# The MLP's normalised rows transposed by a DMA instead of by TensorE

**Trace summary.** How to read it: one execution, slowest core, us unless ns; L and a number is a source line. 1 busy time by engine, 2 the same in 40 slices (tenths; PEclk the granted TensorE clock), 3 DMA queues, 4 the chain that set the end, 5 groups by cost and what they waited for, 6 DMA issues and landing times.

```text
span 2245.6 us, 46021 instructions; the slowest of 8 cores (2233.1 to 2245.6 us)
## 1 busy us (share of the span) xinstructions
PE 2112.3 (94%) x17065; PEld 1149.6 (51%) x17065; DVE 1037.8 (46%) x1992; ACT 1187.2 (53%) x2217; POOL 212.8 (9%) x297
## 2 busy tenths in 40 slices
PE   3999999999899999999788789999999999999998
PEld 1565666565556656656454444444444444444444
DVE  2455555555555565564654443333333333333332
ACT  2566666665888888988687622223232322223222
POOL 2222222222101111110000000000000000000000
PEclk9999999999999999999998999999999999999999
DMA  9522222221535556452463721111112111111101
GB/s 286 137 86 81 95 95 86 82 94 65 108 75 105 108 111 123 86 101 60 93 152 95 158 73 67 47 66 47 67 47 66 48 66 48 57 56 47 61 20 58
DMA packets 104808, 192.10 MB, mean 86 GB/s; under 512 B 42945, under 2 KB 63762, under 8 KB 103698
## 3 DMA queue, kind: packets, MB, share of 16 engines
q1 hardware_dynamic: 63746, 153.49, 20.2%
q0 software_dynamic: 40848, 35.66, 11.3%
HBM read 164.28 MB, written 60.49 MB: 100 GB/s over the span
## 4 chain that ended last, share of the span: by engine, by line
PE 86%; DMA 5%; DVE 4%; issue 2%; ACT 2%; SPq 0%; POOL 0%; DVEq 0%; ACTq 0%; POOLq 0%
PE ps L990 20%; PE ps L977 20%; PE ps L755 13%; PE ps L957 10%; PE ps L1008 6%; PE ps L872 5%; PE ps L746 3%; DMA s_wst<-win 2%; ACT s_PT L1037 1%; DMA x1s<-s_xre 1%; PE ps L735 1%; PE ps L1013 1%; PE ps L906 1%; PE ps L773 1%; DVE s_accS L1488 1%
## 5 line engine op out<-in xcount | busy, mean ns | idle before, releaser
L1037 ACT ACTIVATE s_PT<-ps,s_k_btab 128x1024 bf16<-128x1024 f32 (+1 forms) x544 | 568.1, 1087 | 118.4 <-PE ps L1008 95.0
L977 PE MATMUL ps<-s_fT,s_Wup 128*128 128x512 bf16 (+1 forms) x2304 | 454.9, 359 | 15.7 <-DVE s_fT L1541 12.7
L990 PE MATMUL ps<-s_Wdn,s_upT 128*128 128x512 bf16 (+1 forms) x2112 | 460.9, 379 | 0.0
L957 PE MATMUL ps<-s_KV,s_PT 128*128 128x130 bf16 x4224 | 342.8, 224 | 19.3 <-DVE s_accS L1488 16.9
L977 PEld LDWEIGHTS ps<-s_fT,s_Wup 128*128 128x128 bf16 x2304 | 208.5, 98 | 258.2 <-issue 19.2
L755 PE MATMUL ps<-s_Win,s_hT 128*128 128x512 bf16 (+1 forms) x1320 | 322.1, 388 | 16.5 <-POOL s_Win L1606 16.5
L990 PEld LDWEIGHTS ps<-s_Wdn,s_upT 128*128 128x128 bf16 (+1 forms) x2112 | 206.4, 98 | 243.1
L1193 ACT ACTIVATE s_rst<-ps 128x512 f32<-128x512 f32 (+1 forms) x288 | 158.7, 556 | 308.2 <-PE ps L977 302.8
L957 PEld LDWEIGHTS ps<-s_KV,s_PT 128*128 128x128 bf16 x4224 | 252.9, 99 | 125.4 <-issue 120.0
L1553 DVE TENSOR_TENSOR s_upT<-s_rst 128x512 bf16<-128x512 f32 (+1 forms) x288 | 183.0, 640 | 267.1 <-ACT s_rst L1193 266.9
L1008 PE MATMUL ps<-s_qT,s_KV 64*128 64x256 bf16 (+1 forms) x2176 | 214.4, 276 | 12.1 <-ACT s_PT L1037 9.5
(11 more groups left out here) (184 smaller groups left out, 1970.2 us busy)
## 6 DMA issues: line engine op xcount, KB each, us to landing
s_xin<-xp SPq DMA_DIRECT2D x32, 512.0 KB, 3.3
s_x1r<-x1s SPq DMA_DIRECT2D x32, 512.0 KB, 4.7
s_xres<-x1s SPq DMA_DIRECT2D x32, 512.0 KB, 4.7
yp<-s_yf SPq DMA_DIRECT2D x32, 512.0 KB, 2.9
s_wst<-win SPq DMA_DIRECT2D x5, 2048.0 KB, 22.5
s_xre<-xp SPq DMA_DIRECT2D x19, 512.0 KB, 4.2
x1s<-s_xre SPq DMA_DIRECT2D x19, 512.0 KB, 3.1
kp<-s_kf SPq DMA_DIRECT2D x32, 256.0 KB, 3.1
```

The lines of the kernel that those rows point to most:

```text
L957: ins = pe.matmul(bank[6 + qt][:, s * VW:(s + 1) * VW], lhsT=pt[:, s, q0:q0 + 128], rhs=Vat(h, 2 * m + t), start=m == 0 and t == 0 and s == 0,
L977: ins = pe.matmul(bank[b][:, 0:ntk], lhsT=Wup[:, kc, c_ * 128:(c_ + 1) * 128], rhs=fT[gp % 2][:, kc, 0:ntk], start=kc == 0, stop=kc == 7, ...
L990: ins = pe.matmul(bank[b][0:nt, :], lhsT=upT[:, c_, kk * 128:kk * 128 + nt], rhs=Wdn[c_ // 8][:, c_ % 8, n * 512:(n + 1) * 512], start=c_ ...
L1037: act.activation(out=PT[n % NPT][:, :, 0:w], in_=ps[:, 2 + 2 * sl:4 + 2 * sl, 0:w], func=AF.Exp, bias=C["btab"][:, bi:bi + 1])._wait_ge(S[ ...
```

**Old kernel.**

- median of 3 runs (lowest, highest): 2245.41 us (2243.75, 2247.09)
- profiled execution, time: 2247.16 us
- profiled execution, span of its slowest core: 2245.6 us
- TensorE busy with matmuls: 2112.3 us, 94%
- ScalarE busy: 1187.2 us, 53%
- VectorE busy: 1037.8 us, 46%
- share of TensorE in the chain that ended last: 86%

**Task.**

```python
f = rms(x, g_pre_ffn)
f = jnp.square(jax.nn.relu(f @ w_ff_up)) @ w_ff_down      # 1024 -> 4096 -> 1024
x = x + rms(f, g_post_ffn)
```

**Patch.** The event `FT` goes from TensorE and VectorE to SyncE, which issues one transposing transfer from `fxn` to `fT`, and it stands between the two halves of the tile's down projection instead of behind them. It takes no PSUM bank any more. TensorE waits for the last transfer of a group (semaphore `ftd`) before the group's up projection, and ScalarE waits for a tile's transfer before it writes the next squares into `fxn`. For the first tile of the second group, SyncE takes over the waits that keep `fT1`'s space safe.

```diff
+            if k < len(tiles):
+                ev += [("DN", 2 * tiles[k])]
             if k < len(nxt):
                 ev += [("FT", nxt[k])]
+            if k < len(tiles):
+                ev += [("DN", 2 * tiles[k] + 1)]
...
 TensorE
-            elif kind == "FT":
-                nt = ntok(o)
-                pe.wait_ge(S["fxn"], FFN_POS[o] + 1)
-                for kc in range(8):
-                    ins = pe.transpose(bkb[b][:, kc, 0:nt], fxn[0:nt, kc * 128:(kc + 1) * 128], ident[0:nt, 0:nt])
-                full(ins, b)
             elif kind == "UP":
                 if c_ == 0:
-                    for t in tiles:
-                        freed(pe, ("FT", t))
+                    pe.wait_ge(S["ftd"], 16 * (FFN_POS[tiles[-1]] + 1))
...
 ScalarE, FX
-                    done(act, ("FT", FFN_ORDER[i - 1]))
+                    act.wait_ge(S["ftd"], 16 * i)
...
 VectorE
-            elif kind == "FT":
-                i = FFN_POS[o]
-                gp, q = i // 4, i % 4
...
-                dve.tensor_copy(fT[gp % 2][:, :, q * 128:q * 128 + nt], bkb[b][:, :, 0:nt])._wait_ge(
-                    gfull[b], c + 1).then_inc(gfree[b], 1)
...
 SyncE
+            elif kind == "FT":
+                i = FFN_POS[o]
+                gp, q = i // 4, i % 4
+                if i == 4:
+                    done(sp, ("W2", TILES[-1]))
+                    sp.wait_ge(S["pv"], NP_)
+                    sp.wait_ge(S["eoc"], 2 * NG)
+                if q == 0 and gp >= 2:
+                    done(sp, ("UP", (gp - 2) * 32 + 31))
+                sp.wait_ge(S["fxn"], i + 1)
+                sp.dma_start_transpose(out=fT[gp % 2][:, :, q * 128:q * 128 + ntok(o)],
+                                       in_=fxn[0:ntok(o), :]).then_inc(S["ftd"], 16)
```

More of the change, by code:

```diff
@@ L128 @@
 COST = {"KV": 0.45, "U": 0.45, "F": 0.25, "O": 0.7, "W0": 0.5, "W1": 0.435, "W2": 0.435, "SK1": 0.45, "SK2": 0.45,
-        "SS": 0.5, "SP": 0.45, "SSN": 0.5, "SPN": 0.25, "FT": 0.5, "UP": 1.73, "DN": 6.9}
+        "SS": 0.5, "SP": 0.45, "SSN": 0.5, "SPN": 0.25, "UP": 1.73, "DN": 6.9}
 def expand(events):
@@ L365, in timeline @@
                     at_step(n + 69, ("WU", 13))
-            done += sum(e[4] for e in timed.get(n, []) if e[0] == "FT")
             if gap:
@@ L391, in timeline @@
             if k < len(tiles):
-                ev += [("DN", 2 * tiles[k]), ("DN", 2 * tiles[k] + 1)]
+                ev += [("DN", 2 * tiles[k])]
             if k < len(nxt):
                 ev += [("FT", nxt[k])]
+            if k < len(tiles):
+                ev += [("DN", 2 * tiles[k] + 1)]
             if k < len(tiles):
@@ L401 @@
 BANKED = ("T", "A", "C", "D", "E", "U", "U2", "F", "KV", "O", "W0", "W1", "W2", "QK", "V", "R", "Q2", "K2", "V2",
-          "SK1", "SK2", "SS", "SP", "SSN", "SPN", "FT", "UP", "DN")
+          "SK1", "SK2", "SS", "SP", "SSN", "SPN", "UP", "DN")
 def bank_table(tl):
@@ L439 @@
     + ["ks0", "ks1", "vs0", "vs1", "sadd", "sexp", "sacc", "szero", "adone", "se", "scrw", "scrr", "sfs", "gst", "gpst", "qm"]
-    + ["x1l", "fss", "fln", "fr", "fxn", "gpo", "gpf", "u", "xl", "dss", "dsum", "dln", "dr", "dy", "yst"]
+    + ["x1l", "fss", "fln", "fr", "fxn", "ftd", "gpo", "gpf", "u", "xl", "dss", "dsum", "dln", "dr", "dy", "yst"]
     + ["wup%d" % k for k in range(8)] + ["wdn%d" % k for k in range(4)]
```

**Outcome.** The edit saved 0.89% of the run time.

The changed kernel takes 0.9911 of the time before, 95% interval [0.9892, 0.9929]: 2224.51 and 2225.68 us against a median of 2245.8 us, a gain of about 20 us. (Two more runs gave 2379.59 and 2393.87 us, with the four cores of one die at a granted TensorE clock of about 0.90 and those of the other at 0.98; such runs occur with the kernel before too, up to 2514.55 us, and are left out of every time and ratio here, on both sides.) The profiled execution took 2225.68 us, its slowest core 2224.2 us.

The account below looks back on a forecast made before the run. TensorE's back-to-back MLP matmuls set the end; transposes (17.7 us, at most 2.4 more under the attention) and copy waits (12.7 us) make at most 33 us, 28 to 30 counted: 2245.4 - 28 gives 2217 us, range 2211 to 2290 us.

Parts of the forecast that it names:

- TensorE sets the end in the MLP, and the change takes 28 to 30 us from it: MLP: both projections' matmuls run back to back on TensorE; removing transposes and copy waits saves 28 to 30 us.
- two terms: MLP: 29 tiles' transposes at 0.61 us, 17.7 us, and TensorE's 7 waits for the copy out of PSUM, 12.7 us.
- The first four tiles give at most 2.4 us more: Under the attention: taking the first four tiles' transposes off TensorE saves at most 2.4 us more.
- The transfer must land within 9.1 us for the last tile of a group, 11.0 us for the others; 7.8 us just fits; then nothing waits: MLP, from rows ready: 9.1 us before TensorE waits, 11.0 us before the next square; load plus store, 7.8 us, fits.
- then nothing waits: Whole kernel: with transfers landing in time no engine waits, so 2245.4 - 28 gives 2217 us.
- The way to the other side: Each of 7 groups: transfer lands after 12 us, 36 us lost against about 20 saved, about 2261 us; chance of slower 0.37.

**Why the prediction was right, and where its sum was off.**

The forecast was 2217 us, 28 us less; measured was about 2225 us, 20 us less. The main cause of the gain is that TensorE has neither the transposes nor the wait for VectorE's copy in its chain any more: from a core's first down projection to its end the cores take 860.85 us on the mean instead of 888.32 us, 27.5 us less. The main cause of the difference to the forecast is ScalarE's wait for a transfer under the attention, ahead of that stretch: the first up projection starts 7.4 us later than before, and with a second buffer, which spares ScalarE that wait, it starts 9.5 us earlier.

**"TensorE sets the end in the MLP, and the change takes 28 to 30 us from it."** Right to within a few us: it took 27.5 us. Its two terms were mis-sized in opposite directions; that the errors mostly cancel is luck. The transposes were priced at their busy time, 0.61 us per tile, 17.7 us; put back alone, without a use, they cost 13.0 us, since the next matmul starts 0.45 us behind the first transpose. The wait for the copy was priced at 12.7 us; 14.5 us are left for the heads of the up projections. At a head, the timeline before shows 2.42 us from the first transpose, at 1528.55 us, to the first matmul:

```profile
1530.97 4.26 PE L977 MATMUL ps<-s_fT,s_Wup 128*128 128x512 bf16 x19 [1.82 <-DVE s_fT L1541]
```

That is 0.45 us of transposes and 1.97 us of waiting, of which the view of waits counts 1.82; seven heads make 13.8 us, and the remaining 0.7 us were not followed up.

**"The first four tiles give at most 2.4 us more."** They could give more than that. With the second buffer the first up projection starts 2.1 us earlier than before the change, and the stretch from there to the first down projection is 2.3 us shorter, with a wait of TensorE for a load of `s_oc` that falls from 10.8 to 8.0 us. In the changed kernel ScalarE's wait takes more than this away.

**"The transfer must land within 9.1 us for the last tile of a group, 11.0 us for the others; 7.8 us just fits; then nothing waits."** Right in the MLP, with some room: the 29 transfers there landed 2.7 to 7.5 us after their issue, the median 5.8 us, and neither ScalarE nor TensorE waited for one on any core.

**The step that failed is "then nothing waits" for the whole kernel.** The rows that the deadline was read from lie in the MLP, where the DMA engines are little used; under the attention they are not. Windows of the changed kernel (the last columns are TensorE's clock, the DMA engines' busy share and GB/s):

```profile
1239.00:1255.00 16.00, 8.32 (x96) 4.70 (x93) 7.19 (x15) 6.54 (x10) 0.00 (x0) 0.96 1.07 202
...
1420.00:2224.00 804.00, 795.19 (x3898) 365.35 (x3896) 272.90 (x400) 233.15 (x532) 0.00 (x0) 1.00 0.23 62
```

The first four tiles are transposed under the attention, which the forecast counted only as a small further gain. There the weights of the down projection are loaded in bursts of four on another queue; the third transfer was issued 1.7 us behind the last of a burst and landed after 15.3 us on the slowest core, 12.1 to 15.3 us on the eight. ScalarE, which must not overwrite the rows before they are transposed, waited 7.4 us for it on the slowest core in the middle of the attention, with the attention's exponentials behind it in its queue, and TensorE waited 8.4 us for those.

That this wait is the loss was shown from three sides. With only the first four tiles by DMA the kernel took 2250.8 us, some 5 us more than the one before. With those four left to TensorE and the other 29 by DMA it took 2219.5 us. With all 33 by DMA, the third as late as ever (14.9 us), but a second buffer, so that ScalarE need not wait, it took 2216.1 us, 10 us less than the changed kernel beside it, and the first up projection started 9.5 us earlier. That last time is close to the forecast's 2217 us, though by a larger gain than forecast: 31 us against 28, since the kernel before took 2247.5 us beside it.

That the loads make the transfer late was shown by holding one burst back until the third transfer had landed: it then landed after 4.2 us (4.2 to 6.1 us on the eight cores), the fourth took 23.1 us beside the bursts that followed, and the time, 2223.1 us, hardly moved. ScalarE waited 1.6 us at most in that kernel, so its wait is not the only way in which a collision there costs time: on the slowest core VectorE waited 16.2 us for the mixer's residual rows, where it was 8.6 us in the changed kernel. The Trainium skill, in "DMA: Bandwidth & Descriptors", section "Issuing engines are not separate DMA queues", says that transfers started by ScalarE, SyncE or GpSimd run on the same 16 DMA engines and interleave. The traces agree: the loads are issued by GpSimd and the transfer by SyncE, and yet the transfer was late behind them. No run separates the engines from the memory behind them.

**The way to the other side** named a transfer that lands after 12 us or more in every group. Such a landing occurred, but in one transfer per core, under the attention, and cost about 10 us there.

**What to carry to other kernels.**

A transfer put in the place of an engine's copy needs its deadline worked out at every place where it is issued, not only in the stage that it is meant for; here the tightest place was where another queue's loads came in bursts. Look at who stands behind the wait in the queue of the engine that now waits: a wait for a buffer that nobody is in a hurry for held up the attention's exponentials, and a second buffer of the same size gave back about 10 us. Price a short run of matmuls by the distance between starts (0.45 us here), not by its busy time (0.61 us).

**What the runs showed of the hardware that was not expected.**

- A transposing transfer of 128 x 1024 bf16 (256 KB) landed a median of 5.8 us after its issue in the MLP; a plain store of 256 KB elsewhere in the same kernel took a median of 2.7 us. Its issue held SyncE for 1.2 us, where that of a plain transfer of 512 KB held it for 0.33 us. Beside the bursts of loads the issue itself grew to 3.1 us, and to 8.3 us on the slowest core of the kernel with the burst held back, and SyncE issued nothing else meanwhile.
- After TensorE's stand of 8.4 us its granted clock was 0.54 on the mean of the next 4 us, the lower of its two levels (1.2 GHz) in most of them, and four matmuls of the attention's scores took 0.61 us where they took 0.39 us before; from 1261 to 1265 us it was 1.00. Windows of the changed kernel (the last columns are clock, DMA share and GB/s):

```profile
1257.00:1261.00 4.00, 3.72 (x28) 1.99 (x30) 0.45 (x1) 2.84 (x4) 0.00 (x0) 0.54 1.07 271
1261.00:1265.00 4.00, 4.00 (x47) 2.24 (x46) 0.00 (x0) 3.21 (x4) 0.00 (x0) 1.00 0.25 40
```
